# Layer b's prompt compression moved between the units of its projection: one core, float32

## The chip, the cores and the metric

The kernel runs on one core of a Trainium2 chip, in float32. The metric is device time in microseconds (us), the median of the runs. TensorE multiplies, VectorE and ScalarE read what it leaves in its eight banks, GpSimd (POOL in the profile) does small steps between tiles in on-chip memory, and SyncE (SP) issues all the transfers (DMAs) in the order of its own program.

## What is computed

One inference step of two layers for a prompt of 512 tokens and for 8 sequences of 4 new tokens. Layer b is a sparse attention with a compressed branch. The part that the change moves is the compression of the prompt's keys and values:

```python
def compress_rows(x, pe, w1, w2):            # x [N, Tk, KH, Dh], blocks of 32 rows, every 16 rows
    chunks = x[:, :n_chunk * CMP_STRIDE].reshape(N, n_chunk, CMP_STRIDE, KV_HEADS_B, HEAD_DIM)
    w1r = w1.reshape(CMP_RATIO, CMP_STRIDE, HEAD_DIM, CMP_HIDDEN)
    proj = jnp.einsum('ncjkd,rjde->rncke', chunks, w1r)
    hid = jnp.einsum('jd,jde->e', pe, w1)
    for r in range(CMP_RATIO):
        hid = hid + proj[r, :, r:r + n_cmp]
    return jnp.einsum('ncke,ed->nckd', jax.nn.silu(hid), w2)
# in layer b:
    q_c, q_r, rows, wrows, gates, z = project_b(rms_norm(x, norm_g), w_in, q_gain, k_gain, pos)
    k_cmp = rms_norm(compress_rows(rows[:, :, 0], pe[0], w1[0], w2[0]), k_gain)
    v_cmp = compress_rows(rows[:, :, 1], pe[1], w1[1], w2[1])
```

For the prompt there are 31 compressed tokens for each of four key/value heads. The attention that follows needs them.

## The kernel before

Layer b (`layer_b`) runs its stages one after the other; each is a block at whose end all engines meet. `project_b_stage` multiplies the normed input with the input weights, `compress_prompt_stage` makes the compressed keys and values of the prompt, `attend_b_stage` is the prompt's attention, `sample_b_stage` does the eight sequences and the output.

**Projection.** The weights come in eight chunks of columns (`cols`, L1194 and on): two of queries, three of keys and values, then one with gates and gate columns z (chunk 5, 304 columns), one of z (chunk 6, 512) and one of z (chunk 7, 256). Each chunk has five units: four tiles of 128 tokens and the sample tile (t = 4) with its 32 rows. So there are 40 units, 0 to 39, and 30 to 34 are chunk 6, 35 to 39 chunk 7. In a unit TensorE makes eight steps (L1351; four products in each for the sample tile, L1348) into one of three banks. ScalarE then reads the bank: for chunks 5 to 7 it makes gates and z (L1418, L1423, L1412). VectorE and GpSimd have work only with the units 0 to 24.

Chunks 0 to 6 take turns in the two halves of one buffer (`region`), so chunk 5 lies in the second half and chunk 6 in the first; chunk 7 has a place of its own. The pages of the prompt's rows (`pages0`) lie in the second half and the first compression weights (`w1`, 2 MB) in the first. So the pages may be loaded once chunk 5 is multiplied, and `w1` once chunk 6 is.

**SyncE's program** issues, at the end of each of the chunks 0 to 5, the weights of the chunk after the next and two copies from cache to output (L1251, L1252, issued at L231). Behind chunk 5 there are only the two copies. Then come the loads of four pages, which read back the rows that the stage has stored (L1280), and a small store of gates (L1282). It waits for the end of chunk 6 and runs `load_compress_weights`: `w1` in four transfers (L1768), the second weights `w2` (L1769), the position rows (L1770) and twice the key gains (L1772). Eight small loads of gates follow (L1289), and the stage waits until they have landed (L1292).

**Compression** (class `Compress`, with its own copy for the sample sequences). For the prompt there are eight turns: each is two transposes of page columns into one bank (L1598), from which VectorE and ScalarE each copy a half (`copy_out`, L1678, L1680). The next turn waits for both copies. Then 16 hidden products for keys and 16 for values (L1613; the trace shows each float32 product, other than a transpose, as two records, so x32 for each set), each set followed by a silu on ScalarE (L1689); token products (L1628); for the keys squares on ScalarE, a sum on VectorE, the root on GpSimd (L1721, L1723) and the scaling on VectorE (L1740); then the keys are turned (L1638) and kept. The 32 products of the position rows with `w1` (L2589, here called bias products) give the silu its bias, through a copy, a small turn (L2594) and another copy (L2624). In the stage before, the sample tile's z is turned at its start (L2580).

Of the kernel before, what the change touches and what calls it, by code (L numbers as in the profile page):

```python
# [8 lines left out]
ACT = mybir.ActivationFunctionType  # L9
F32 = mybir.dt.float32  # L10
# [3 lines left out]
P = 128  # L14
# [42 lines left out]
def constants():  # L57
# [61 lines left out]
    for name, a in parts.items():  # L119
# [8 lines left out]
            "pa_w0", "pa_w1", "pb_w0", "pb_w1", "pb_w_last", "cmp_w", "cp_pages0", "cs_pages0", "cs_pages1", "oa_w", "ob_w"]  # L128
# [1053 lines left out]
def project_b_stage(S, hT, W, QP, KT, ROWS, WINR, Z, GATES, T_rows, T_z, T, weights, pages0):  # L1182
# [11 lines left out]
    for c in range(NC):  # L1194
        for t in range(TILES + 1):
            u = Unit()
            u.c, u.t, u.g, u.v = c, t, 0, len(units)
            u.s = t == TILES
            u.q, u.kv = c < 2, 2 <= c < 5
            u.qk = u.q or u.kv  # L1200
            u.i = u.v if u.qk else u.v - 25
            u.heads = (2 if u.s else 8) if u.q else (2 if u.s else 4)
            u.R = 2 * NS if u.s and u.kv else P
            u.ri = u.i if c < 2 else u.i - 5
            units.append(u)
    qk_units = units[:25]
    with ExitStack() as ctx:
# [3 lines left out]
        tabs = sb("tables", [P, 2, 2, TILES + 1, DH])  # L1211
        sq = sb("squares", [P, 512])
        ss, rstd = sb("square_sum", [P, 2, 8]), sb("rstd", [P, 2, 8])
        ms = sb("mean_square", [P, 8])
        normed = sb("normed", [P, 2, 512])
        straight = sb("straight", [P, 512])
        swapped = sb("swapped", [P, 512])
# [14 lines left out]
        TP, TR = S.banks[3:5], S.banks[5:7]  # L1232
        with S.block() as block:
            @block.sync
            def _(sp):
# [48 lines left out]
                load_compress_weights(S, sp, weights)  # L1284
# [10 lines left out]
            def _(pe):  # L1295
# [18 lines left out]

                def weight_rows(u, k):
# [15 lines left out]
                for u in units:  # L1331
# [3 lines left out]
                    if u.t == 0 and u.c == NC - 1:  # L1335
                        pe.wait_ge(s_w_last, 16)
                    elif u.t == 0:
# [24 lines left out]
                    if u.v >= LAG and (units[u.v - LAG].q or units[u.v - LAG].c in (3, 4)):  # L1362
                        turn(units[u.v - LAG])

            @block.scalar
            def _(act):
# [23 lines left out]
                for u in units:  # L1390
# [45 lines left out]
                    if u.v >= LAG and (units[u.v - LAG].q or units[u.v - LAG].c in (3, 4)):  # L1436
                        evacuate(units[u.v - LAG])

            @block.gpsimd
            def _(pool):  # L1440
                nc.gpsimd.memset(T.q[:, :, :, :, :, :, :], 0.0).then_inc(s_zero, 1)
                for u in qk_units:
# [28 lines left out]
                    if u.q:  # L1471
# [4 lines left out]
                        for k2 in range(2):  # L1476
                            nc.gpsimd.tensor_tensor(plain[:, i % 3, 0:DH * H].rearrange("p (g k d) -> p k g d", g=G, d=DH)[:, k2],
                                                    n3[:, G * k2:G * (k2 + 1), :], gain, ALU.mult).then_inc(s_pl, 1)

            @block.vector  # L1480
            def _(dve):
# [63 lines left out]
                dve.wait_ge(s_q, 8 * NB)  # L1545


class Compress:
# [12 lines left out]
    def __init__(self, S, pfx, items, weights, pages, s_pg, landed, KC_T, VC, banks, ctx):  # L1561
        def sb(name, shape):
            return ctx.enter_context(S.nc.sbuf_tensor(pfx + name, shape, F32))
# [197 lines left out]
def load_compress_weights(S, sp, weights):  # L1761

    A, s_w = S.dram, S.lasting_sem("cmp_w")
    w1, w2, pe_rows, _, _, gains, _ = weights
# [4 lines left out]
    sp.dma_start(w2[:, :, :], A["b_cmp_w2"][0].rearrange("v e d -> e v d")).then_inc(s_w, 16)  # L1769
    sp.dma_start(pe_rows[:, :], A["b_cmp_pe"][0].rearrange("v (m a) d -> (v m) (a d)", a=2)).then_inc(s_w, 16)  # L1770
    for i in range(2):
        sp.dma_start(gains[:, i, :], A["b_k_norm"].broadcast_to((P, DH))).then_inc(s_w, 16)  # L1772
# [788 lines left out]
def compress_prompt_stage(S, KC_P, VC_P, weights, pages, T_z, T):  # L2561

    nc = S.nc
    s_pg = [S.lasting_sem("cp_pages0")]
    w1, _, pe_rows, peT, pe_hid, gains, gain = weights
    s_zt, s_pet, s_petc, s_ph, s_phc, s_pht, s_pre = (
        S.sem("pp_" + n) for n in ("z_turned", "turned", "copied", "hidden", "hidden_copied", "hidden_turned", "hidden_done"))
    ZB, PB, HB_ = S.banks[3:6]

    def landed(pe, it, s_pg):  # L2570
        pe.wait_ge(s_pg[0], 16 * (SEQ // PAGE))
    with ExitStack() as ctx:
        hid_rows = ctx.enter_context(nc.sbuf_tensor("pp_hidden_rows", [2 * NS, HID], F32))
        C = Compress(S, "cp_", [2], weights, [pages], s_pg, landed, KC_P, VC_P, (S.banks[0], S.banks[1], S.banks[2]), ctx)
        with S.block() as block:
            @block.tensor
            def _(pe):
                ident = S.const("ident")
                for j in range(2):
                    ins = nc.tensor.transpose(ZB[:, j * P:(j + 1) * P], T_z[:, j * P:(j + 1) * P], ident)  # L2580
                ins.then_inc(s_zt, 1)
                pe.wait_ge(S.lasting_sem("cmp_w"), 16 * 8)
                nc.tensor.transpose(PB[:, 0:32], pe_rows[:, :], ident[0:32, 0:32])
                nc.tensor.transpose(PB[:, 128:256], gains[:, :, :].rearrange("p a d -> p (a d)"), ident).then_inc(s_pet, 1)
                C.pe_step(pe, 0)
                pe.wait_ge(s_petc, 2)
                for rm in range(16):
                    for kv in range(2):
                        ins = nc.tensor.matmul(HB_[kv * NS:(kv + 1) * NS, 0:HID], peT[:, 16 * kv + rm:16 * kv + rm + 1].broadcast_to((P, NS)),  # L2589
# [146 lines left out]
```

## Time and profile before

| | us |
|---|---|
| time, median of 3 runs (1255.56 to 1257.34) | 1255.86 |
| the profiled execution's own time | 1254.82 |
| its span, first to last instruction | 1252.7 |
| TensorE busy in the span | 1181.5 |
| compression stage, last product of projection to first of the attention | 30 |

The page lists busy time of each engine, then the span in 40 slices of 31.3 us, in tenths. PEclk is the granted clock of TensorE, 9 for full speed (2.4 GHz), 5 for half (1.2 GHz). In the timeline a bracket gives the idle time of the engine just before, and what ended it; PEq is TensorE's sequencer, mostly a barrier. A matmul's end is modelled, so consecutive ones overlap a little.

### The profile page before, as it was taken

To read this page: it belongs to the slowest core of one execution; us is meant where nothing else is said; L and a number is where in the kernel's file an instruction comes from. 1 tells how busy PE (TensorE), PEld (TensorE's weight loads), DVE (VectorE), ACT (ScalarE), POOL (GpSimd) and SP (SyncE) were. 2 spreads that over 40 slices of the span, in tenths; PEclk is the share of its full clock that TensorE was granted. 3 is DMA by queue.
4 is the path that set the end of the run, shared out by engine and by line. 5 is a ranking of instruction groups with operands and counts; after the bars stand their busy time and mean duration, and the time that the engine had idled before them with its cause. 6 is when DMAs were issued, how large, how long until landed. Compare 5 with 4: busy or idle time off the path is not lost. (4 is left out here: it accounts for less than half of the span.)

```text
span 1252.7 us, 20991 instructions
## 1 busy us (share of the span) xinstructions
PE 1181.5 (94%) x7934; PEld 770.3 (61%) x7934; DVE 460.7 (37%) x1205; ACT 394.9 (32%) x920; POOL 302.3 (24%) x418
## 2 busy tenths in 40 slices
PE   7999999999899999799999987999988989998998
PEld 4675676677677863355445566555557768686653
DVE  2333333000355731344124004666652353636411
ACT  4111111111466520322113224666652233424200
POOL 0666665000000000077233002554530000000000
PEclk9999999999999999999999989999998989999999
DMA  7333344584120898146578944201008746554801
GB/s 265 135 135 134 144 168 169 190 291 139 63 91 1 328 389 308 37 168 231 205 265 316 303 74 137 62 12 59 2 22 215 200 112 198 160 174 125 213 22 50
DMA packets 89021, 197.61 MB, mean 158 GB/s; under 512 B 9898, under 2 KB 41562, under 8 KB 87770
## 3 DMA queue, kind: packets, MB, share of 16 engines
q1 hardware_dynamic: 88922, 196.27, 47.4%
q8 instruction: 64, 1.05, 0.4%
q14 instruction: 35, 0.29, 0.1%
HBM read 185.56 MB, written 73.28 MB: 207 GB/s over the span
## 5 line engine op out<-in xcount | busy, mean ns | idle before, releaser
L464 PE MATMUL bank<-region,la_hT 128*128 128x512 f32 x640 | 283.5, 599 | 0.0
L464 PEld LDWEIGHTS bank<-region,la_hT 128*128 128x128 f32 x640 | 173.0, 275 | 93.5 <-issue 44.0
L1351 PE MATMUL bank<-region,lb_oT 128*128 128x512 f32 (+1 forms) x448 | 185.2, 569 | 0.4 <-DVE lb_oT L268 0.4
L1351 PEld LDWEIGHTS bank<-region,lb_oT 128*128 128x128 f32 x448 | 83.5, 190 | 88.4 <-issue 83.9
L1613 PE MATMUL bank<-cs_chunks_turned,region 128*128 128x252 f32 x512 | 122.9, 386 | 8.2 <-ACT cs_hidden L1689 7.4
L1613 PEld LDWEIGHTS bank<-cs_chunks_turned,region 128*128 128x128 f32 x512 | 94.7, 194 | 22.0 <-issue 9.5
L1678 DVE COPY cs_chunks_turned<-bank 64x512 f32<-64x512 f32 x64 | 43.7, 684 | 83.8 <-PE bank L1598 83.6
L1680 ACT ACTIVATE cs_chunks_turned<-bank 64x512 f32<-64x512 f32 x64 | 38.0, 593 | 108.8 <-PE bank L1598 108.7
L540 POOL TENSOR_TENSOR pa_swapped<-pa_normed,pa_tables 128x256 f32<-128x256 f32 (+1 forms) x60 | 50.2, 855 | 69.0 <-DVE pa_normed L555 69.0
L2020 POOL TENSOR_SCALAR ab_probs<-ab_probs,ab_rec,lb_gates 128x128 f32<-128x128 f32 (+3 forms) x96 | 58.4, 625 | 33.4 <-DVE ab_rec L2066 33.3
L495 ACT ACTIVATE pa_squares<-bank 128x512 f32<-128x512 f32 (+1 forms) x30 | 16.0, 533 | 155.3 <-PE bank L464 147.7
L1721 POOL TENSOR_SCALAR cs_ms<-cs_ss 63x4 f32<-63x4 f32 x8 | 1.5, 188 | 226.2 <-DVE cs_ss L1732 226.2
L2348 PE MATMUL bank<-region,lb_oT 128*128 128x512 f32 x128 | 55.9, 595 | 0.0
L1915 PE MATMUL bank<-lb_kT,lb_qp 64*128 64x512 f32 (+3 forms) x256 | 53.1, 491 | 1.5 <-PEq L164 1.2
L1990 ACT ACTIVATE ab_probs<-ab_probs,ab_low 128x128 f32<-128x128 f32 (+3 forms) x96 | 52.5, 551 | 0.0
L745 POOL TENSOR_TENSOR la_z<-la_z,aa_rec 128x512 f32<-128x512 f32 x4 | 4.2, 1044 | 187.3 <-DVE aa_rec L760 187.3
L2052 DVE CUSTOM_DVE_ANT_0 ab_probs<-bank,consts 128x128 f32<-128x128 f32 (+3 forms) x96 | 43.0, 486 | 16.5 <-PE bank L1915 16.5
L1400 ACT ACTIVATE pb_squares<-bank 128x256 f32<-128x256 f32 (+3 forms) x25 | 10.8, 430 | 118.8 <-PE bank L1351 113.8
L547 DVE TENSOR_REDUCE pa_square_sum<-pa_squares 128x8 f32<-128x512 f32 (+1 forms) x30 | 18.1, 604 | 75.9 <-ACT pa_squares L495 75.9
L530 POOL TENSOR_TENSOR pa_rstd<-pa_mean_square,consts 128x8 f32<-128x8 f32 (+1 forms) x30 | 43.5, 1451 | 2.5
L1867 ACT ACTIVATE region<-bank 128x512 f32<-128x512 f32 (+3 forms) x64 | 27.8, 434 | 47.0 <-PE bank L1926 46.7
L2348 PEld LDWEIGHTS bank<-region,lb_oT 128*128 128x128 f32 x128 | 24.0, 190 | 30.2 <-issue 30.2
(340 smaller groups left out, 1800.9 us busy)
## 6 DMA issues: line engine op xcount, KB each, us to landing
region<-in_a_w_in SPq DMA_DIRECT2D x9, 2048.0 KB, 8.0
out_new_dil_s<-in_cache_dil SPq DMA_DIRECT2D x8, 2032.0 KB, 13.5
region<-in_b_w_in SPq DMA_DIRECT2D x6, 2048.0 KB, 8.4
region<-in_cache_dil SPq DMA_DIRECT2D x11, 1024.0 KB, 14.1
sa_cache<-in_cache_dil SPq DMA_DIRECT2D x9, 1024.0 KB, 11.1
lb_qp<-in_cache_nsa_paged SPq DMA_DIRECT2D x32, 256.0 KB, 4.4
region<-in_cache_nsa_paged SPq DMA_DIRECT2D x32, 256.0 KB, 4.3
sb_sel_keys<-in_cache_nsa_paged SPq DMA_DIRECT2D x64, 128.0 KB, 3.5
```

Source lines behind the costliest of these rows:

```text
L464: ins = nc.tensor.matmul(U[u.v % 3][:, :], permuted(hT[:, k, :], u.g, u.t), W[:, u.c % 2, k, :], start=(k == 0), stop=(k == KC - 1))
L530: nc.gpsimd.tensor_tensor(rstd[:, i % 2, 0:H], ms[:, 0:H], S.const("half_power")[:, 0:H], ALU.pow).then_inc(s_rstd, 1)
L540: nc.gpsimd.tensor_tensor(o3[:, :, lo:lo + HALF], n3[:, :, HALF - lo:DH - lo], tab, ALU.mult).then_inc(s_sw, 1)
L1351: ins = nc.tensor.matmul(U[u.v % 3][:, 0:n], hT[:, k, u.t * P:(u.t + 1) * P], weight_rows(u, k), start=(k == 0), stop=(k == KC - 1))
L1613: ins = nc.tensor.matmul(self.hid_bank[:, 0:KVH * nb], self.w1[:, kv, off, mm, :], self.chunksT[:, y % 2, :, mm, off:off + nb], start=(rm ...
L1678: nc.vector.tensor_copy(dst, src).then_inc(self.s_ev[0], 1)
L1680: nc.scalar.activation(dst, src, ACT.Copy).then_inc(self.s_ev[1], 1)
L1915: nc.tensor.matmul(SC[u][:, 0:b.N], QP[b.j][part, 1, g, own_q], KT[part, 1 if b.win else 0, b.j, 0:b.N], start=True, stop=True).then_inc(s ...
L1990: nc.scalar.activation(slots[i][:, 0:b.N], slots[i][:, 0:b.N], ACT.Exp, bias=low[:, i:i + 1], scale=-1.0, accum_out=den[:, i:i + 1]).then_ ...
L2020: nc.gpsimd.tensor_scalar(slots[i][:, 0:b.N], slots[i][:, 0:b.N], rec[:, i:i + 1], GATES[:, b.t, at:at + 1], ALU.mult, ALU.mult).then_inc( ...
L2052: nc.vector.tensor_tensor_reduce(slots[i][:, 0:b.N], SC[u][:, 0:b.N], S.const("causal")[:, (TILES - 1 - b.t) * P:], -SCALE, 3e38, ALU.add, ...
L2348: ins = nc.tensor.matmul(B[6 + v % 2][:, :], oT[:, k, t * P:(t + 1) * P], W_out[:, k, half * 512:half * 512 + 512], start=(k == 0), stop=( ...
```

## The change

The stage `compress_prompt_stage` is gone; its work goes into `project_b_stage`. From unit 30 on (`START`), TensorE calls `compress(i)` behind unit 30 + i: turn 0 behind unit 31, one more behind each unit, the small turns behind unit 36, the bias products, turn 7 and the keys' hidden products behind unit 37, the values' hidden products and the keys' tokens behind unit 38. The values' tokens and the turn of the keys come behind the last unit. In chunk 7 the sample tile is now the first unit. ScalarE's and VectorE's parts are put into their programs at the same places. The loads are split: the four small ones now come before the pages, and `w1` alone stays behind chunk 6. The tiles of the compression take the memory of projection tiles that are done with (`work`, `later`). The core of the diff:

```diff
-        for t in range(TILES + 1):
+        for t in range(TILES + 1) if c < NC - 1 else (TILES, *range(TILES)):
...
+        def landed(pe, it, s_pg):
+            pe.wait_ge(s_pg[0], 16 * (SEQ // PAGE))
+        C = Compress(S, "cp_", [2], weights, [pages], [S.lasting_sem("cp_pages0")], landed, KC_P, VC_P,
+                     (S.banks[3], S.banks[4], S.banks[5]), ctx, make=later)
+        START = len(units) - 10
...
                 sp.wait_ge(s_u, 5 * (NC - 2))
                 sp.wait_ge(S.s_rows_out, 16 * TILES)
+                load_small_weights(S, sp, weights)
                 back = A["new_rows_p"][0, 0].rearrange("(b p a) s h d -> b p a (s h d)", a=2, p=64)
                 for b in range(SEQ // PAGE):
                     lo = 64 * (b % 2)
-                    sp.dma_start(pages0[lo:lo + 64, b // 2, :, :], back[b, :, :, 0:512]).then_inc(S.lasting_sem("cp_pages0"), 16)
+                    sp.dma_start(pages[b // 2][lo:lo + 64, :, :], back[b, :, :, 0:512]).then_inc(S.lasting_sem("cp_pages0"), 16)
                 sp.wait_ge(s_lin, 5)
                 sp.dma_start(A["scratch_gates"], GATES[0:NS, TILES, :]).then_inc(s_gs, 16)
                 sp.wait_ge(s_u, 5 * (NC - 1))
-                load_compress_weights(S, sp, weights)
+                load_hidden_weights(S, sp, weights)
...
+                def compress(i):
+                    if 1 <= i < 8:
+                        C.turn(pe, i - 1)
+                    if i == 6:
+                        for j in range(2):
+                            ins = nc.tensor.transpose(HB_[:, j * P:(j + 1) * P], T_z[:, j * P:(j + 1) * P], ident)
+                        ins.then_inc(s_zt, 1)
+                        pe.wait_ge(S.lasting_sem("cmp_small"), 64)
+                        nc.tensor.transpose(SIDE[:, 256:288], pe_rows[:, :], ident[0:32, 0:32])
+                        nc.tensor.transpose(SIDE[:, 384:512], k_gains[:, :, :].rearrange("p a d -> p (a d)"), ident).then_inc(s_pet, 1)
+                    if i == 7:
+                        pe.wait_ge(s_petc, 2)
+                        pe.wait_ge(s_zc, 1)
+                        pe.wait_ge(S.lasting_sem("cmp_w"), 64)
+                        for rm in range(16):
+                            for kv in range(2):
+                                at = 16 * kv + rm
+                                ins = nc.tensor.matmul(HB_[kv * NS:(kv + 1) * NS, 0:HID], peT[:, at:at + 1].broadcast_to((P, NS)),
+                                                       w1[:, kv, rm // 8, rm % 8, :], start=(rm == 0), stop=(rm == 15),
+                                                       skip_group_check=True)
+                        ins.then_inc(s_ph, 1)
+                        C.turn(pe, 7)
+                        for quarter in range(4):
+                            C.hidden(pe, 0, quarter)
+                        pe.wait_ge(s_phc, 1)
+                        nc.tensor.transpose(SIDE[:, 288:288 + 2 * NS], hid_rows[:, :], ident[0:2 * NS, 0:2 * NS]).then_inc(s_pht, 1)
+                    if i == 8:
+                        for quarter in range(4):
+                            C.hidden(pe, 1, quarter)
+                        C.tokens(pe, 0)
+
+                def ending(i):
+                    if i == 0:
+                        C.tokens(pe, 1)
+                    else:
+                        C.turn_keys(pe, 0)
...
+                    if u.v >= START:
+                        compress(u.v - START)
+                for i in range(2):
+                    ending(i)
...
+                    i = u.v - START
+                    if 1 <= i < 8:
+                        C.copy_out(act, i - 1, 1)
+                    if i == 6:
+                        act.wait_ge(s_zt, 1)
+                        nc.scalar.activation(T.zT[:, :], HB_[:, 0:2 * P], ACT.Copy).then_inc(s_zc, 1)
+                    if i == 7:
+                        C.copy_out(act, 7, 1)
+                        act.wait_ge(s_pre, 1)
+                        C.silu(act, 0)
+                    if i == 8:
+                        C.silu(act, 1)
+                        C.act_finish(act, 0)
+                C.act_finish(act, 1)
...
-def load_compress_weights(S, sp, weights):
+def load_small_weights(S, sp, weights):
+
+    A, s_w = S.dram, S.lasting_sem("cmp_small")
+    _, w2, pe_rows, _, _, gains, _ = weights
+    sp.dma_start(w2[:, :, :], A["b_cmp_w2"][0].rearrange("v e d -> e v d")).then_inc(s_w, 16)
+    sp.dma_start(pe_rows[:, :], A["b_cmp_pe"][0].rearrange("v (m a) d -> (v m) (a d)", a=2)).then_inc(s_w, 16)
+    for i in range(2):
+        sp.dma_start(gains[:, i, :], A["b_k_norm"].broadcast_to((P, DH))).then_inc(s_w, 16)
+
+
+def load_hidden_weights(S, sp, weights):
...
     for kv in range(2):
         for a in range(2):
             src = A["b_cmp_w1"][0, kv].rearrange("(m a) d e -> a d m e", a=2)[a]
             sp.dma_start(w1[a * DH:(a + 1) * DH, kv, :, :, :].rearrange("p r m e -> p (r m) e"), src).then_inc(s_w, 16)
```

VectorE's program gets the eight copies, the copies for the bias and the three steps of the keys behind its last step of projection; GpSimd's gets its two small steps.

## Rows read from the trace of the kernel before

**Rows 1.** The page: busy time by engine, granted clock in 40 slices.
```profile
PE 1181.5 (94%) x7934; PEld 770.3 (61%) x7934; DVE 460.7 (37%) x1205; ACT 394.9 (32%) x920; POOL 302.3 (24%) x418
...
PEclk9999999999999999999999989999998989999999
```

**Rows 2.** Busy by stretch: PE, PEld, DVE, ACT, POOL; clock, DMA share, GB/s.
```profile
692.80:721.90 29.10, 29.10 (x145) 13.70 (x144) 0.00 (x0) 6.35 (x12) 0.00 (x0) 1.00 0.89 291
...
739.00:772.00 33.00, 21.93 (x191) 17.04 (x179) 6.83 (x22) 6.50 (x15) 2.45 (x4) 0.79 0.10 33
```

**Rows 3.** Timeline of TensorE, 724 to 772 us: start, us, line, operation, count [idle].
```profile
724.10 14.08 PE L1351 MATMUL bank<-pb_plain_and_rotated,lb_oT 128*128 128x256 f32 x64
738.11 1.10 PE L1348 MATMUL bank<-pb_plain_and_rotated,lb_oT 128*32 128x64 f32 x64
743.05 0.66 PE L2580 MATMUL bank<-consts,lb_s_z 128*128 128x128 f32 x2 [3.84 <-PEq L164]
...
748.38 5.21 PE L2589 MATMUL bank<-region,lb_peT 128*32 128x128 f32 x64
...
754.51 0.38 PE L1598 MATMUL bank<-consts,region 128*128 128x128 f32 x2
754.73 1.05 PE L1613 MATMUL bank<-cp_chunks_turned,region 128*128 128x124 f32 x8
...
759.41 3.81 PE L1613 MATMUL bank<-cp_chunks_turned,region 128*128 128x124 f32 x32 [0.99 <-ACT cp_hidden L1689]
...
766.58 0.61 PE L1628 MATMUL bank<-lb_w,cp_hidden 128*31 128x64 f32 x8 [2.80 <-DVE cp_keys L1740]
...
769.21 2.08 PE L1915 MATMUL bank<-lb_kT,lb_qp 64*128 64x512 f32 x4 [1.20 <-PEq L164]
```

**Rows 4.** Timeline of ScalarE, chunk 6: its read of units 31 and 32.
```profile
708.59 0.84 ACT L1423 ACTIVATE lb_z<-bank,pb_x_rstd 128x256 f32<-128x256 f32 x2 [6.03 <-PE bank L1351]
715.46 0.84 ACT L1423 ACTIVATE lb_z<-bank,pb_x_rstd 128x256 f32<-128x256 f32 x2 [6.03 <-PE bank L1351]
```

**Rows 5.** Timeline of SyncE's issues, 694 to 745 us.
```profile
695.28 0.61 SPq L231 DMA_DIRECT2D out_new_dil_s<-in_cache_dil  x1
695.99 3.40 SPq L1280 DMA_DIRECT2D region<-out_new_rows_p  x4
...
724.23 5.13 SPq L1768 DMA_DIRECT2D region<-in_b_cmp_w  x4
729.40 2.66 SPq L1769 DMA_DIRECT2D lb_w<-in_b_cmp_w  x1
...
733.72 5.11 SPq L1289 DMA_DIRECT2D lb_s_gates<-scratch_gates  x8
```

**Rows 6.** By line, issue to landing: last two copies, pages, w1, gains.
```profile
DMA to landing us min/median/max: 10.9/17.0/23.1
...
L1280 SPq DMA_DIRECT2D region<-out_new_rows_p x4: 603/622/1413, 696.0 to 698.8; - x4
DMA to landing us min/median/max: 21.7/22.2/22.6
...
L1768 SPq DMA_DIRECT2D region<-in_b_cmp_w x4: 620/764/2489, 724.2 to 726.9; - x4
DMA to landing us min/median/max: 5.3/8.1/10.8
...
L1772 SPq DMA_DIRECT2D lb_k_gains<-in_b_k_norm x2: 423/428/432, 732.8 to 733.2; - x2
DMA to landing us min/median/max: 5.6/5.6/5.7
```

**Rows 7.** Busy by microsecond, columns as in rows 2: the granted clock.
```profile
741.00:742.00 1.00, 0.00 (x0) 0.00 (x0) 0.00 (x0) 0.00 (x0) 0.00 (x0) 0.65 0.00 0
...
751.00:752.00 1.00, 1.00 (x16) 0.92 (x14) 0.00 (x0) 0.00 (x0) 0.00 (x0) 0.73 0.00 0
...
772.00:773.00 1.00, 1.00 (x8) 0.67 (x4) 1.00 (x3) 0.97 (x3) 0.00 (x0) 0.99 0.00 0
```

More of the change, by code:

```diff
@@ L1210, in project_b_stage, with later @@
         gains = sb("gains", [P, 2, DH])
-        tabs = sb("tables", [P, 2, 2, TILES + 1, DH])
-        sq = sb("squares", [P, 512])
+        work = sb("work", [P, 3840])
+        tabs = work[:, 0:1280].rearrange("p (i w t d) -> p i w t d", i=2, w=2, t=TILES + 1)
+        normed = work[:, 1280:2304].rearrange("p (i e) -> p i e", i=2)
+        straight, swapped, sq = (work[:, at:at + 512] for at in (2304, 2816, 3328))
         ss, rstd = sb("square_sum", [P, 2, 8]), sb("rstd", [P, 2, 8])
         ms = sb("mean_square", [P, 8])
-        normed = sb("normed", [P, 2, 512])
-        straight = sb("straight", [P, 512])
-        swapped = sb("swapped", [P, 512])
+        used = [0]
+        def later(shape):
+            n = int(np.prod(shape[1:]))
+            flat = work[0:shape[0], used[0]:used[0] + n]
+            used[0] += n
+            assert used[0] <= 3840
+            if len(shape) == 2:
+                return flat
+            names = "abcd"[:len(shape) - 1]
+            return flat.rearrange(f"p ({' '.join(names)}) -> p {' '.join(names)}", **dict(zip(names, shape[1:])))
         both = sb("plain_and_rotated", [P, 6, 512])
@@ L1232, in project_b_stage @@
         TP, TR = S.banks[3:5], S.banks[5:7]
+        w1, _, pe_rows, peT, pe_hid, k_gains, k_gain = weights
+        s_zt, s_zc, s_pet, s_petc, s_ph, s_phc, s_pht, s_pre = (
+            S.sem("pp_" + n) for n in ("z_turned", "z_copied", "turned", "copied", "hidden", "hidden_copied", "hidden_turned", "hidden_done"))
+        HB_, SIDE = S.banks[6:8]
+        def landed(pe, it, s_pg):
+            pe.wait_ge(s_pg[0], 16 * (SEQ // PAGE))
+        C = Compress(S, "cp_", [2], weights, [pages], [S.lasting_sem("cp_pages0")], landed, KC_P, VC_P,
+                     (S.banks[3], S.banks[4], S.banks[5]), ctx, make=later)
+        hid_rows = later([2 * NS, HID])
+        START = len(units) - 10
         with S.block() as block:
@@ L1478, in _ @@
                                                     n3[:, G * k2:G * (k2 + 1), :], gain, ALU.mult).then_inc(s_pl, 1)
+                C.pool_program(pool)
             @block.vector
@@ L1545, in _, with __init__ @@
                 dve.wait_ge(s_q, 8 * NB)
+                for x in range(6):
+                    C.copy_out(dve, x, 0)
+                dve.wait_ge(s_pet, 1)
+                nc.vector.tensor_copy(peT[:, :], SIDE[:, 256:288]).then_inc(s_petc, 1)
+                nc.vector.tensor_copy(k_gain[:, :], SIDE[:, 384:385]).then_inc(s_petc, 1)
+                C.copy_out(dve, 6, 0)
+                dve.wait_ge(s_ph, 1)
+                nc.vector.tensor_copy(hid_rows[:, :], HB_[0:2 * NS, 0:HID]).then_inc(s_phc, 1)
+                C.copy_out(dve, 7, 0)
+                dve.wait_ge(s_pht, 1)
+                nc.vector.tensor_copy(pe_hid[:, :], SIDE[:, 288:288 + 2 * NS:NS]).then_inc(s_pre, 1)
+                C.key_squares(dve, 0)
+                C.key_scale(dve, 0)
+                C.keep(dve, 0)
 class Compress:
-    def __init__(self, S, pfx, items, weights, pages, s_pg, landed, KC_T, VC, banks, ctx):
+    def __init__(self, S, pfx, items, weights, pages, s_pg, landed, KC_T, VC, banks, ctx, make=None):
         def sb(name, shape):
+            if make:
+                return make(shape)
             return ctx.enter_context(S.nc.sbuf_tensor(pfx + name, shape, F32))
```

80 lines of the change are left out of this document (7 added, 73 removed).

## The prediction

> **What bounds the kernel now.** I read the page's list of engine shares first. TensorE is busy 94% of the span [rows 1], so outside a few places only less TensorE work, or less waiting of TensorE, can shorten the kernel. The slices of the granted clock then show where it waits: the first dip below 9 is slice 24, 752 to 783 us, and it spills from the slice before [rows 1]. The busy table by stretch makes it precise. From 692.8 to 721.9 us, the end of chunk 5 and the four tiles of chunk 6, TensorE is busy all 29.10 us and the DMA engines 0.89 of the time. From 739 to 772 us, the stage that compresses the prompt's keys and values, TensorE is busy 21.93 of 33.00 us at a mean clock of 0.79 [rows 2]. So about 11 us of waiting and some us of low clock are to be had there, and the stretch into which the work goes has no free TensorE time but a crowded DMA queue. That second fact is what decides.
>
> The timeline of TensorE gives the stage's pieces [rows 3]. Projection ends at about 739.2 us, the first turn starts at 743.05, released by the barrier 3.84 us later. The bias products run 748.38 to 753.5, the second half of the hidden products starts at 759.41 and takes 3.81, the tokens of the values wait 2.80 us for the scaled keys and start at 766.58, and the next stage starts at 769.21. The clock rows say that the granted clock began to fall within the microsecond from 741, after TensorE had stood since 739.2, and was back at full only from about 751.7 us, 3.4 us after the dense bias products began. In the next stage it was low again at its start and back at 772.0, 2.8 us after the first product [rows 7].
>
> **The change part by part.** All times are differences to the profiled execution (1254.82 us, span 1252.7). The median of the three runs, 1255.86 us, is 1.04 above it, and I add the differences to the median.
>
> *1. The pages.* The change asks for the first turn right behind unit 31, the second unit of chunk 6. ScalarE reads a unit as it ends, so the unit that ScalarE starts at 708.59 is unit 31, and unit 32 is the one at 715.46; a unit takes 6.87 us [rows 4]. TensorE thus stands at its wait for all four pages from 708.5 us. SyncE issues the pages from 695.99, right behind a copy of a cache of which nothing is needed soon, issued at 695.28 [rows 5]. That copy lands 23.1 us after issue, and the pages, in the same queue, 21.7 to 22.6 us after theirs; the last was issued at 698.8, so all are there at 721.4 us [rows 6]. In the kernel before nothing waited for them, since the stage began 20 us later. In the new one SyncE also issues four small loads (products' second weights, position rows, two gains) before the pages. They took 4.3 us to issue (729.40 to 733.72) [rows 5], so the pages are issued up to 4.3 us later. What that does to the landing is not shown; the bounds are 0 and 4.3 us. I take 1.2: the last of these small loads landed at 733.2 + 5.7 = 738.9, against 726.9 + 10.8 = 737.7 for the large load ahead of them [rows 6], and it is the queue's backlog, not the issue, that sets the pages' landing. So the pages are there at 722.6 us, and TensorE stands **14.1 us** (12.9 to 17.2). Behind this wait on TensorE are all remaining units; ScalarE and VectorE wait for the turn, and SyncE's load of the first weights for the end of chunk 6.
>
> A page of the Trainium skill would make this wait vanish: "DMA: Bandwidth & Descriptors", section "Anatomy of one DMA", fits one transfer as 2.0 us plus its bytes at 436 GB/s, an estimate of 2.6 us for a page of 256 KB. By it the pages would land before they are wanted. The trace has 22 us where the page's fit has 2.6, so the trace does not agree, and the measurement decides.
>
> *2. The clock after it.* A stop of 3.8 us was enough to bring the clock to half [rows 3, 7], so this one is. It comes back 2.8 us (next stage) or 3.4 us (bias products) after dense work resumes, 8.7 us after the first, sparse, turn at 743.05 [rows 3, 7]. Here whole units follow at once, so I take 3.0 us at half rate, **1.5 us** lost (1.4 to 4.4).
>
> *3. Turns 0 to 3 in chunk 6.* A pair of transposes between other products takes 0.22 us of TensorE (754.51 to 754.73) [rows 3]. Four are **0.9 us**. Their copies on ScalarE and VectorE lie beside the 6.87 us of a unit, in which ScalarE stands idle for 6.03 [rows 4]. If that cover were gone, each turn would wait for its copy about as the second hidden products waited for ScalarE, 0.99 us [rows 3], 4 us in all.
>
> *4. From the end of chunk 6 on.* Before, this end is at 724.10 (unit 34 ends and chunk 7 starts) and the next stage's first product at 769.21: 45.1 us [rows 3]. After, counted from the same end: the sample unit, now first, 0.9 (it started at 738.11 and took 1.10 with the tail of the last product), turn 4 0.2, a unit of chunk 7 3.5 (14.0 us for four, 724.10 to 738.11), turn 5 and four small turns 0.65 (three pairs at 0.22), another unit 3.5, turn 6 0.2, together 8.95 us [rows 3]. There TensorE wants the first weights. They are issued at the end of chunk 6 as before, 724.23, and the last lands at 737.7, 13.6 us after that end [rows 5, 6]. So there is a **second stop of 4.65 us**. The small loads stood behind these in the queue, so taking them away doesn't help. After such a stop the clock is low again, and the bias products, 5.2 us before with 3.4 of them at half [rows 3, 7], take 4.0 (bounds 2.7 and 5.2). Then turn 7 0.2, first hidden products 3.75 (as the second: 3.81 with the tail of the last), one small turn 0.2, a unit 3.5, second hidden products 3.75, tokens 0.5 (0.61 with the tail), the last unit 3.5 [rows 3]. Sum so far 13.6 + 4.0 + 0.2 + 3.75 + 0.2 + 3.5 + 3.75 + 0.5 + 3.5 = 33.0. The last unit covers the chain through squares, sum, root and scaling, which before held TensorE for 2.80 us. The tail is unchanged: 766.58 to 769.21, 2.6 us [rows 3]. Total 35.6 against 45.1: **minus 9.5 us**, in which the 3.84 us at the old barrier are contained. That wait was SyncE's: its eight small gate loads end at 738.83 and must land [rows 5]. After the change they still follow the first weights, but end some 15 us behind chunk 6, well within 35.6; the cover is the moved work itself.
>
> *5. The next stage's start.* Its first score tile took 2.08 us for four products at half clock [rows 3], where full clock would take about half. TensorE is now busy up to the tail, so I count **minus 0.9 us** (bounds minus 1.0 and 0). Memory views, allocation and the order of chunk 7 change no instruction's size; the four copies that SyncE has in flight are the same. I count them as nothing.
>
> **Sum:** 14.1 + 1.5 + 0.9 - 9.5 - 0.9 = **+6.1 us**: 1254.82 becomes 1260.9, and the median 1255.86 becomes **1262.0 us**.
>
> **The rivals.** *Pages in time (faster).* If the backlog doesn't hold them, and they land as the first of the large loads did in an empty queue, 5.3 us after issue [rows 6], the last would be there at about 708.4 us and terms 1 and 2 vanish: 0.9 - 9.5 - 0.9 = -9.5, 1246.4 us. The point from which it decides is a stop of about 8 us, pages at 716.5. Against it stand the four landings themselves and the DMA share of 0.89 in that stretch [rows 2, 6]; for it only that a copy of a cache might have been served beside the pages. Chance 0.08. (The fit of the page of the Trainium skill named under 1 would lead to this case.)
>
> *The small loads count in full (deeper).* If the landing moves with the issue, 4.3 instead of 1.2, pages at 725.7, and with a clock that comes back late (2.9 more), the time is 1265 to 1268. For it: the four pages' landings follow their issue at almost constant 22 us [rows 6]. Chance 0.17.
>
> *No second stop.* If the first weights come by the time they are wanted, 4.65 us and the low clock under the bias products (1.3) go: 1256.0, no change. Against it: 13.6 against 8.95 us, both from rows. It also covers that the change hides the stage's waits but the units' other work absorbs part of the first stop. Chance 0.05.
>
> **How the numbers follow.** The forecast, two stops that cost more than the stage's waits did, has 0.70. Its own range is 1259 to 1266, from the bounds of the landing, the bias products and the next stage's clock. With the deeper case I give 1257.5 to 1267. A measurement of this kernel can tell about 0.2% (2.5 us) from no change. Slower by more: 0.87 (forecast and deeper case); within: 0.05; faster: 0.08.
>
> **What would show it.** In the new profile TensorE should stand from 708.5 to about 722.6 us before the first turn, released by the pages' loads, with the clock at half when it resumes. A second stop of 4 to 5 us should lie before the bias products, released by the first weights. Between the last unit and the next stage's first product should lie about 2.6 us in place of 30. The forecast is wrong if the first stop is under 8 us, or if a wait between units (for a copy by ScalarE or VectorE) shows up beside the two.

## The result, and the profile after

| | before | after |
|---|---|---|
| median of the runs, us | 1256.47 (1255.56 to 1257.34, 5 runs) | 1268.12 (1264.99 to 1271.03, 5 runs) |
| the profiled execution, us | 1254.82 | 1266.0 |
| its span, us | 1252.7 | 1264.2 |
| first product of chunk 6 to first of the attention, us | 74.65 | 86.26 |

The ratio is 1.0083, with an interval from 1.0064 to 1.0102: slower by 0.8%, or 10.4 us on a time of 1255.86. The forecast of +6.1 had the sign and the two stops. It was some 4 to 5 us too small: 1255.86 times the ratio is 1266.3, near the upper end of the range. The two medians of the table by themselves differ by 11.7 us (a ratio of 1.0093, inside the interval), and the median after is 1.1 us beyond the range.

The page of the kernel after, for [rows 1]: its span, the shares of the engines and the granted clock by slice.

```profile
span 1264.2 us, 20968 instructions
PE 1181.6 (93%) x7934; PEld 770.0 (61%) x7934; DVE 460.6 (36%) x1205; ACT 394.5 (31%) x920; POOL 301.5 (24%) x418
...
PEclk9999999999999999899999799999998989999999
```

TensorE's work is what it was, 1181.6 against 1181.5 us; the span is 11.5 us longer, all of it waiting. The dip of the granted clock has moved and is deeper. Before, it is an 8 in the 24th slice, 720 to 752 us (the prediction put that slice one too late, at 752 to 783; no number rests on it). After, it is a 7 in the 23rd, 695 to 727 us, where the first stop lies. The 8 in the 17th, near 506 us, is far ahead of the change.

The busy table over one stretch in each kernel, from the first product of chunk 6 to the first of the attention: bounds and length, then busy time (and instructions) of PE, PEld, DVE, ACT, POOL, then clock, DMA share, GB/s. First before, then after.

```profile
694.55:769.20 74.65, 63.60 (x425) 42.51 (x424) 5.14 (x15) 14.55 (x38) 1.21 (x3) 0.93 0.50 131
```

```profile
695.84:782.10 86.26, 63.69 (x426) 43.17 (x424) 5.14 (x16) 14.54 (x38) 1.23 (x3) 0.88 0.42 113
```

Equal work of TensorE, 11.6 us more time. This stretch is the measure for the experiments too, since chunk 6 does not start at the same moment in two profiles: it is 1.3 us later here, though the programs are alike up to that point, and that 1.3 is no part of the change.

Where the 11.6 us lie is seen in the timeline of TensorE after, which answers to [rows 3]: start, length, line, operation, count, and in brackets the idle time in front with what ended it.

```profile
695.84 14.00 PE L1413 MATMUL bank<-region,lb_oT 128*128 128x512 f32 x32
725.66 0.69 PE L1695 MATMUL bank<-consts,region 128*128 128x128 f32 x2 [15.82 <-DMA region<-out_new_rows_p]
726.15 8.43 PE L1413 MATMUL bank<-region,lb_oT 128*128 128x512 f32 x16
734.42 0.38 PE L1695 MATMUL bank<-consts,region 128*128 128x128 f32 x2
734.63 7.03 PE L1413 MATMUL bank<-region,lb_oT 128*128 128x512 f32 x16
...
743.70 0.44 PE L1695 MATMUL bank<-consts,region 128*128 128x128 f32 x2
744.07 1.10 PE L1410 MATMUL bank<-pb_plain_and_rotated,lb_oT 128*32 128x64 f32 x64
746.22 0.41 PE L1695 MATMUL bank<-consts,region 128*128 128x128 f32 x2 [1.05 <-ACT pb_work L1777]
...
754.25 0.38 PE L1695 MATMUL bank<-consts,region 128*128 128x128 f32 x2
758.39 5.35 PE L1357 MATMUL bank<-region,lb_peT 128*32 128x128 f32 x64 [3.76 <-DMA region<-in_b_cmp_w]
763.67 0.44 PE L1695 MATMUL bank<-consts,region 128*128 128x128 f32 x2
...
779.24 0.63 PE L1725 MATMUL bank<-lb_w,pb_work 128*31 128x64 f32 x8
...
782.10 6.12 PE L2017 MATMUL bank<-lb_kT,lb_qp 64*128 64x512 f32 x24 [1.39 <-PEq L164]
```

Turn 0 is asked for right behind unit 31 and waits 15.82 us for the pages: the first stop. The unit behind it takes 8.43 us where the next takes 7.03, with the granted clock at 0.50 to 0.52 from 725 to 729 us. Turn 4, at 746.22, waits 1.05 us for ScalarE, and the bias products 3.76 us for the first weights: the second stop. The end of chunk 6 moves from 29.55 us behind its start (724.10 less 694.55) to 47.86 us, +18.3. From that end to the attention are 38.4 us in place of 45.1, -6.7. Together that is the 11.6. From the attention's first product to the end of the span are 482.1 us against 483.5, -1.4, and 11.6 - 1.4 + 1.3 of drift is the 11.5 of the spans.

SyncE's issues in the kernel after, for [rows 5], and, by line, time of one issue (least, median, most, ns), moments of the issues and time to landing, for [rows 6]:

```profile
696.57 0.63 SPq L231 DMA_DIRECT2D out_new_dil_s<-in_cache_dil  x1
697.30 0.61 SPq L1862 DMA_DIRECT2D lb_w<-in_b_cmp_w  x1
...
698.58 1.64 SPq L1865 DMA_DIRECT2D lb_k_gains<-in_b_k_norm  x2
700.26 9.19 SPq L1304 DMA_DIRECT2D region<-out_new_rows_p  x4
...
743.83 5.09 SPq L1874 DMA_DIRECT2D region<-in_b_cmp_w  x4
```

```profile
DMA to landing us min/median/max: 10.8/16.3/21.7
...
L1304 SPq DMA_DIRECT2D region<-out_new_rows_p x4: 557/612/6930, 700.3 to 702.5; - x4
DMA to landing us min/median/max: 21.8/22.4/23.1
...
DMA to landing us min/median/max: 20.7/21.6/22.5
...
L1874 SPq DMA_DIRECT2D region<-in_b_cmp_w x4: 621/980/2384, 743.8 to 746.5; - x4
DMA to landing us min/median/max: 5.3/8.5/11.7
```

The first landing row is that of the copies, the third that of the gains. The pages are issued 4.3 us later than before (700.26 against 695.99), of which 1.3 is the drift and 3.0 the small loads in front of them, and take as long to land, 22.4 us in the median; the last is there at 702.5 + 23.1 = 725.6. A gain of 32 KB, which now stands behind the copies in the same queue, took 22.5 us. Before, behind the first weights, it took 5.7 [rows 6]. The first weights land at 746.5 + 11.7 = 758.2, 14.5 us behind the end of chunk 6.

### The profile page after: what moved, and what is told of

The parts are those of the page before. It is cut to its first block and busy times, and to the rows that moved or that the text cites. A ratio compares the mean times of both kernels' runs of the same rounds, so it can differ in the third digit from the quotient of the medians.

```text
span 1264.2 us, 20968 instructions
## 1 busy us (share of the span) xinstructions
PE 1181.6 (93%) x7934; PEld 770.0 (61%) x7934; DVE 460.6 (36%) x1205; ACT 394.5 (31%) x920; POOL 301.5 (24%) x418
## 3 DMA queue, kind: packets, MB, share of 16 engines
q8 instruction: 64, 1.05, 0.4%
## 5 line engine op out<-in xcount | busy, mean ns | idle before, releaser
L1466 ACT ACTIVATE pb_work<-bank 128x256 f32<-128x256 f32 (+3 forms) x25 | 10.7, 430 | 118.9 <-PE bank L1413 113.8
## 6 DMA issues: line engine op xcount, KB each, us to landing
region<-in_cache_dil SPq DMA_DIRECT2D x11, 1024.0 KB, 14.1
```

## The experiments

My theory: the first stop comes from what stands ahead of the pages in SyncE's queue, the two copies above all, the small loads for the rest; the second from placing the bias products ahead of the first weights' landing. One rival was that the stop is the pages' own (the rows must be read back, whatever is ahead of them), so that moving the copies buys nothing. Another was that the gain of such a move would come from the copies' new place, not from the stop. The third was that the old stage's loss was in one wait that can be had without the move. The kernels and what they gave; a ratio is against runs of the kernel before on the same chip. The last two kernels were run once each.

| kernel | median, us | ratio (interval) | stretch, us |
|---|---|---|---|
| before | | | 74.65 |
| after | 1268.12 | 1.0083 (1.0064 to 1.0102) | 86.26 |
| small loads behind the pages | 1265.33 | 1.0068 (1.0047 to 1.0089) | 83.04 |
| copies behind the loads | 1247.45 | 0.9930 (0.9910 to 0.9951) | 69.78 |
| first weights' products one unit later | 1262.60 | 1.0053 (1.0036 to 1.0070) | 81.33 |
| copies behind, and products later | 1246.08 | 0.9911 (0.9886 to 0.9936) | 64.28 |
| before, loads split alone | 1253.88 | 0.9970 (0.9955 to 0.9984) | 71.16 |
| before, copies behind alone | 1257.07 | 1.0005 (0.9994 to 1.0017) | 75.34 |
| 16 filling products in the first stop | 1266.36 | | 84.35 |
| 19 filling products in the first stop | 1263.09 | | 84.12 |

**The small loads behind the pages.** From the kernel after:

```diff
-                load_small_weights(S, sp, weights)
                 back = A["new_rows_p"][0, 0].rearrange("(b p a) s h d -> b p a (s h d)", a=2, p=64)
                 for b in range(SEQ // PAGE):
                     lo = 64 * (b % 2)
                     sp.dma_start(pages[b // 2][lo:lo + 64, :, :], ...)
+                load_small_weights(S, sp, weights)
```

> The changed kernel with one edit: the four pages are issued before the four small loads. Theory (TensorE's loss is its wait for the pages, and the small loads in front count with some 3 us, as the last page landed at 725.6 us in place of 721.4, 1.3 us of which the kernel was late anyway): the first stop shrinks from 15.8 us to about 12.9, and the time falls by about 3 us against the changed kernel, to about 1263 to 1265. Rival (only the backlog of the copy counts, the small loads with 1.2 us as in the prediction): about 1 us. Rival (the page loads' issue, which took 9.2 us, is what delays them): the stop stays at 15 to 16 us.

TensorE's timeline of this kernel, the first turn; and SyncE's issues:

```profile
722.24 0.69 PE L1695 MATMUL bank<-consts,region 128*128 128x128 f32 x2 [12.51 <-DMA region<-out_new_rows_p]
```

```profile
697.17 3.06 SPq L1303 DMA_DIRECT2D region<-out_new_rows_p  x4
...
701.76 7.14 SPq L1865 DMA_DIRECT2D lb_k_gains<-in_b_k_norm  x2
```

The first stop is 12.51 us in place of 15.82, from the same start (chunk 6 at 695.73 against 695.84). The pages' issue moved by 3.1 us (697.17 against 700.26): the loads count in full. The stretch is 3.2 us shorter, and 12.5 us of stop remain, which the small loads do not explain. The ratios' intervals overlap, so the price of the loads rests on timelines, not on the medians. It is not the same in every profile. In the kernel with the products one unit later, which has the loads in front, they took 2.22 us to issue (696.58 to 698.80), and its first stop is 14.69 us, 2.2 longer than here. So the four small loads cost 2.2 to 3.3 us, about the time of their issue. The rival of a long issue falls too: the four pages took 9.19 us to issue in the kernel after and 3.06 here, and they still land 20.7 to 23.0 us after it.

**The copies behind the loads.** The two copies that SyncE issues at the end of chunk 5 go behind the pages and the store of gates:

```diff
-                        copy_kept(S, sp, 3, [c])
-                        copy_kept(S, sp, 2, [c])
+                        if c < 5:
+                            copy_kept(S, sp, 3, [c])
+                            copy_kept(S, sp, 2, [c])
...
                 sp.dma_start(A["scratch_gates"], GATES[0:NS, TILES, :]).then_inc(s_gs, 16)
+                copy_kept(S, sp, 3, [5])
+                copy_kept(S, sp, 2, [5])
                 sp.wait_ge(s_u, 5 * (NC - 1))
```

> The changed kernel with one edit: the two copies from cache to output behind chunk 5 are issued after the small loads, the pages and the store of gates, not before them. Theory (the copies' backlog in SyncE's queue holds the pages): the pages land some 5 to 8 us after their issue, the first stop of 15.8 us and the 1.4 us of half clock behind it go, and the time is 1248 to 1251, faster than the kernel before by 6 to 8 us. Rival (steps put between the units cost by themselves, through copies, turns and order, and the pages are only one of several waits): the first stop shrinks, but other waits take its place and the time stays at or above the kernel before, 1256 or more. Rival (the pages are late because they read back rows that were just stored, whatever stands ahead of them): the stop stays above 10 us.

TensorE's timeline of this kernel, and the landing of its pages:

```profile
694.60 14.00 PE L1416 MATMUL bank<-region,lb_oT 128*128 128x512 f32 x32
708.44 0.38 PE L1698 MATMUL bank<-consts,region 128*128 128x128 f32 x2
708.66 7.03 PE L1416 MATMUL bank<-region,lb_oT 128*128 128x512 f32 x16
...
739.66 6.35 PE L1360 MATMUL bank<-region,lb_peT 128*32 128x128 f32 x64 [3.93 <-DMA region<-in_b_cmp_w]
```

```profile
L1305 SPq DMA_DIRECT2D region<-out_new_rows_p x4: 598/624/982, 697.4 to 699.7; - x4
DMA to landing us min/median/max: 6.5/7.1/8.4
```

The first stop is gone, with no bracket before turn 0, and so is the long unit behind it. The pages land 6.5 to 8.4 us after issue, with the small loads still ahead of them, and are there at 708.1, just in time. The stretch falls by 16.5 us; the stop and the clock behind it were 15.8 + 1.4, and the bias products take 1.0 more here. With 1247.45 us this kernel is 0.7% faster than before. So the pages' 22 us were the copies' place in the queue, and not the reading back of stored rows. Behind the pages the copies do not hold them: here they are issued at 701.6 and 702.4, while pages are still under way, and the last page lands 8.4 us after its issue. How the pages would fare with the copies in another queue, no run shows. The Trainium skill says in "DMA: Bandwidth & Descriptors", section "Queues, rings and completion order", that each DMA engine takes the descriptors of one queue in the order of its ring; the two sets of landings, 22.4 and 7.1 us in the median, agree with it.

Not all of the win is located. The ratio stands for 6 to 11 us less than before, the stretch for 4.9. In the profiles another 2.2 lie behind the attention's first product (481.3 against 483.5 us to the end of the span), a part that scatters by more than that from profile to profile.

**The control: the copies moved in the kernel before.** The same edit on the kernel before, to see whether the copies' new place is worth something by itself.

> The kernel before with the other edit alone: the two copies behind chunk 5 are issued after the pages and the store of gates. A control for the run of the changed kernel with the copies behind the pages. Theory (in the kernel before nothing waits for the pages, they landed 20 us ahead of their first use): no change within 0.2%, and the gain of that other run is the removed stop, not the copies' place as such. Rival (these copies slow the projection or the stage by themselves): faster by several us here too.

The pages land 7.2 to 7.9 us after their issue here too, in place of 21.7 to 22.6. The ratio is 1.0005 (0.9994 to 1.0017) and the stretch 75.34 us: no change. The gain of the move lies in the pages that something waits for, and only the changed kernel waits for them that early.

**The first weights' products one unit later.** From the kernel after: what TensorE and ScalarE do behind unit 37 goes behind unit 38, and what they did behind unit 38 behind unit 39.

```diff
-                    if i == 7:
+                    if i == 8:
                         pe.wait_ge(s_petc, 2)
...
-                    if i == 8:
+                    if i == 9:
+                        C.tokens(pe, 0)
                         for quarter in range(4):
                             C.hidden(pe, 1, quarter)
-                        C.tokens(pe, 0)
```

> The changed kernel with everything that needs the first weights one unit later: bias products, turn 7 and the keys' hidden products behind unit 38, the keys' tokens and then the values' hidden products behind the last unit. Theory (the second stop, 3.8 us, is the landing of these weights, 14.5 us after the end of chunk 6, and a unit of 3.5 us covers it): the stop shrinks to under 0.5 us, the bias products take about 3 us in place of 5.35 at most, the tail grows by the second silu (about 0.6 us); 3 to 5 us less than the changed kernel, 1263 to 1265. Rival (the work in the tail loses its cover, the chain of the keys is no longer hidden): gain and loss cancel within 1 us.

TensorE's timeline of this kernel:

```profile
757.39 3.69 PE L1357 MATMUL bank<-region,lb_peT 128*32 128x128 f32 x64 [0.27 <-DMA region<-in_b_cmp_w]
...
773.65 0.63 PE L1725 MATMUL bank<-lb_w,pb_work 128*31 128x64 f32 x8 [0.45 <-ACT pb_work L1786]
```

The second stop shrinks from 3.76 to 0.27 us and the bias products from 5.35 to 3.69, their time at full clock; a new wait of 0.45 us comes in front of the values' tokens, which have lost their cover. The stretch is 4.9 us shorter: 3.5 of stop, 1.7 of clock, less 0.45, and the first stop of this profile was 14.69, 1.1 less, with a slower unit behind it (9.28 us, +0.85). The second stop was placement alone.

**Both edits.**

> Both edits, copies behind the pages and the first weights' work one unit later. Theory: both stops go, 1244 to 1247, faster than the kernel before by 9 to 12 us. Rival (interleaving costs by itself): 1253 or more. If only the second stop stays, because the copies now stand in front of the first weights in SyncE's queue: 1249 to 1252.

The stretch is 64.28 us, 10.4 less than before, with TensorE busy 60.47 of it at clock 1.00, and the median is 1246.08. The stretch says 5.5 us more than with the copies alone; the medians differ by 1.4 and their intervals overlap. This profile began chunk 6 at 698.38, 3.8 us later than that of before, for reasons that lie ahead of the change. That this kernel beats the one with the copies moved alone is therefore not settled. That both beat the kernel before is.

**The kernel before with the loads split.** The four small loads go ahead of the pages, as in the change; the compression stays a stage of its own, and its bias products wait for the first weights alone.

```diff
                 sp.wait_ge(S.s_rows_out, 16 * TILES)
+                load_small_weights(S, sp, weights)
...
                 sp.wait_ge(s_u, 5 * (NC - 1))
-                load_compress_weights(S, sp, weights)
+                load_hidden_weights(S, sp, weights)
...
-                pe.wait_ge(S.lasting_sem("cmp_w"), 16 * 8)
+                pe.wait_ge(S.lasting_sem("cmp_small"), 64)
...
                 pe.wait_ge(s_petc, 2)
+                pe.wait_ge(S.lasting_sem("cmp_w"), 64)
```

> The kernel before with one part of the change alone: the four small loads are issued before the pages, so that behind chunk 6 SyncE issues only the first weights and then the gate loads. The compression stays a stage of its own. Theory (the 3.84 us at the barrier ahead of the old stage are SyncE's, whose eight gate loads end 4.3 us earlier without the small loads before them): the stage begins about 3 us earlier, when SyncE's last gate load has landed or the first weights have, and the time falls by 2 to 3 us, to about 1253. Rival (the barrier costs that much by itself, or the first weights' landing at 737.7 us and their bias products are the bound): less than 1 us.

TensorE's timeline of this kernel, where the old stage begins:

```profile
740.88 0.41 PE L2586 MATMUL bank<-consts,lb_s_z 128*128 128x128 f32 x2 [1.78 <-PEq L164]
```

The barrier costs 1.78 in place of 3.84 us, since SyncE reaches its last loads earlier; TensorE's busy time in the stretch falls from 63.60 to 62.17 us, as the mean clock rises from 0.93 to 0.97. That is 2.1 + 1.4 of the 3.5 by which the stretch is shorter, and the ratio is 0.9970 (0.9955 to 0.9984). So of the 6.7 us that the change won behind chunk 6, an edit of SyncE's order, with the waits split to match, has 3.5, without any stop in chunk 6: nothing waits for the pages before 740.

**The first stop filled.** To tell the wait from the clock behind it, products that nothing reads are put into the stop; they add work, and the wait for the pages stays.

```diff
                 def compress(i):
+                    if i == 1:
+                        for d in range(16):
+                            nc.tensor.matmul(SIDE[:, :], hT[:, d % KC, 0:P], hT[:, d % KC, 0:512], start=True, stop=True)
                     if 1 <= i < 8:
```

> The changed kernel with 16 products of 128 x 512 without use (into a bank that is free there) in the first stop, ahead of turn 0, about 13.7 us of TensorE's time. Its output is the reference's. Theory (the stop costs its length and then some 1.4 us more, because the unit behind it runs at half clock at first): the pages still end the stop at the same time, the unit behind turn 0 takes 7.0 us in place of 8.4, and from chunk 6's start to the attention's first product it is 1 to 2 us shorter than 86.3 us, as far as the pages land alike. Rival (the longer unit has another cause than the clock): it stays at 8.4 us.

TensorE's timeline of this kernel, and its busy table by microsecond (columns as in the stretch table):

```profile
709.93 13.90 PE L1343 MATMUL bank<-lb_oT 128*128 128x512 f32 x32
725.75 0.60 PE L1698 MATMUL bank<-consts,region 128*128 128x128 f32 x2 [1.92 <-DMA region<-out_new_rows_p]
726.14 8.60 PE L1416 MATMUL bank<-region,lb_oT 128*128 128x512 f32 x16
```

```profile
724.00:725.00 1.00, 0.00 (x0) 0.00 (x0) 0.00 (x0) 0.00 (x0) 0.00 (x0) 1.00 0.37 80
726.00:727.00 1.00, 1.00 (x4) 0.48 (x3) 0.42 (x1) 0.38 (x1) 0.00 (x0) 0.50 0.00 0
```

The expected 7.03 us for the unit behind did not come: 1.92 us of standing were left, and the clock fell to 0.50 all the same, after TensorE had started again (0.94 in the microsecond in between). The turn came at 725.75, as in the kernel after, so the busy TensorE neither held up nor sped up the pages. On the clock the run decided nothing, so three more products were added:

> As the run with 16 products without use in the first stop, but 19 of them, about 16.5 us, so that no idle time is left before turn 0 (with 16 the stop was still 1.92 us long, the granted clock fell behind it all the same, and the unit behind turn 0 took 8.60 us). Its output is the reference's. Theory (the longer unit is the half clock that follows an idle TensorE): the stop is gone, the granted clock stays at 1.00 from 710 to 735 us and the unit takes 7.0 us. Rival (the unit behind turn 0 is long for another reason, for instance that it starts behind a wait for a load): 8.4 to 8.6 us again.

```profile
708.42 16.47 PE L1343 MATMUL bank<-lb_oT 128*128 128x512 f32 x38
724.73 0.38 PE L1698 MATMUL bank<-consts,region 128*128 128x128 f32 x2
724.95 7.03 PE L1416 MATMUL bank<-region,lb_oT 128*128 128x512 f32 x16
```

That is TensorE's timeline with 19. Without a stop the unit takes 7.03 us again, at a clock of 1.00. So the 1.4 us are the clock's, and they follow from standing, as far as one profile of each kernel can show it.

## Why the prediction was right or wrong

**The first stop** was forecast at 14.1 us and is 15.82, inside its bounds. That it would come, at whose hands and from where its 22 us come was right, and the copies' move shows it. The step that failed is the share of the small loads: "I take 1.2" of the 4.3 us by which the pages' issue moves. The landing moved by 725.7 - 721.4 = 4.3 us, of which 1.3 is the drift and 3.0 the loads. With the loads behind the pages 2.2 to 3.3 us came back. I had argued that a small load behind a large one adds 1.2 us, from a queue that was empty behind it. Here every load in the queue, large or small, landed about 20 to 23 us after its issue, so a later issue was a later landing. The rival with the loads in full, 0.17, had this right, and for the reason it gave: the landings before follow their issue at almost constant 22 us. Its size is partly luck. It took 4.3 us for the loads, as they issued before, with one issue of 2.66 us among them [rows 5]. Here they took 3.0, and the drift made up the rest of its landing at 725.7. Its other half, a clock that comes back late here, did not come: **the clock behind the stop** cost 1.4 us for a forecast of 1.5.

The DMA engines were hardly used while the small loads were under way. The busy table of the kernel after, where the last column but one is the DMA share (a transfer counts in the microsecond in which its packets start, so a share above 1 runs on into the next):

```profile
712.00:713.00 1.00, 0.00 (x0) 0.00 (x0) 0.00 (x0) 0.00 (x0) 0.00 (x0) 0.50 1.87 590
...
717.00:718.00 1.00, 0.00 (x0) 0.00 (x0) 0.00 (x0) 0.00 (x0) 0.00 (x0) 0.50 0.10 23
```

The share is 1.87 at 712, the end of the copies, and 0.10 at 717, when the gains (landed by 721.6) and the pages were still to come. A share of 0.89 over the whole stretch [rows 2] did not show that. What the queue did in those microseconds is open.

**The turns** were forecast at 0.9 us. The first three cost about 1.1 (18.3 less 15.82 and 1.40); the fourth stands at the end of chunk 6, ahead of the second stop. The cover that I named, a unit of 6.87 us, is not there for turn 3's copies: the sample unit between turn 3 and turn 4 takes 0.9 us, and ScalarE has other reads and copies of sample tiles first. That is the wait of 1.05 us, of the size given for a lost cover (0.99). The forecast named such a wait as what would make it wrong. It lies ahead of the second stop, which is set by a landing, so I take it to be absorbed there; no run took it away by itself.

**From the end of chunk 6** the forecast was 35.6 us, and 38.4 are measured. This is the larger miss, in four terms. The bias products start 14.7 us after that end, not 13.6, since the weights land 0.9 later behind it than before (14.5). They take 5.35 us, not 4.0: I had the clock falling during the stop and coming back early in the products. It fell only after they had begun, as the busy table shows:

```profile
757.00:758.00 1.00, 0.00 (x0) 0.00 (x0) 0.00 (x0) 0.00 (x0) 0.00 (x0) 1.00 0.23 9
...
759.00:760.00 1.00, 1.00 (x21) 1.00 (x18) 0.00 (x0) 0.00 (x0) 0.00 (x0) 0.84 0.00 0
760.00:761.00 1.00, 1.00 (x13) 1.00 (x11) 0.00 (x0) 0.00 (x0) 0.00 (x0) 0.50 0.00 0
...
763.00:764.00 1.00, 1.00 (x15) 0.80 (x12) 0.22 (x1) 0.00 (x0) 0.00 (x0) 0.95 0.00 0
```

Full clock at 757 while TensorE stands, half at 760 while it works, back at 763. The units and products from there to the last unit's end were 15.6 us for 15.4, and the tail 2.86 for 2.6. The sum is 1.1 + 1.3 + 0.2 + 0.3 = 2.9 us; the measured difference is 2.8. The second stop itself shows as 3.76 and not 4.65 us because TensorE comes to it 2.0 us later than forecast, 1.05 of it the wait for ScalarE, and the products start only 1.1 later.

**The attention's start** won 1.0 us for a forecast of 0.9: from its first product to the first transposes behind it are 6.05 us (782.10 to 788.15) in place of 7.08 (769.21 to 776.29), with the clock at 1.00 from the beginning, where it was 0.50 before. The other 0.4 of the 1.4 lie further on and are within the scatter of that part.

Term by term against +6.1: the stop 1.7, the clock -0.1, the turns 0.2, the part behind chunk 6 2.8, the attention -0.5, and 1.3 us of drift ahead of chunk 6 make 5.4, and 6.1 + 5.4 = 11.5. The mechanism of the two stops held. The share of the small loads and the bias products, with the landing they wait for, were mis-sized, all to the same side, and the cover of turn 4 was not there.

**The rivals.** Pages in time: refuted as the change stands, 15.8 us of stop where 8 decides. It is what the kernel is once the copies are moved: 1247.45 us measured, 1246.4 worked out. That these are so close is partly luck: in that profile the part behind chunk 6 wins 5.5 us and not 9.5, and the span is 7.0 us shorter. The Trainium skill's fit in "DMA: Bandwidth & Descriptors", "Anatomy of one DMA", is given for transfers that GpSimd issues, and the pages are SyncE's, so the 2.6 us were a rough estimate. They are still some 4 us short of the 6.5 us of the first page there, but far nearer to it than to the 22 us. No second stop: refuted, and shown to be one unit's placement.

## What to carry to other kernels

When work is moved to an earlier place, look up when the data it needs land, not when they are issued: a load that nobody waited for can be 15 us late without a trace of it in the waits. Then look at what stands ahead of it in its queue. Here two copies that nobody awaits, put behind the awaited loads, turned +0.8% into -0.7%, and four small loads ahead of the pages cost 2.2 to 3.3 us. Where a wait is on SyncE's order, try that order alone first, as half of the win behind chunk 6 was there without moving any work.

## What the runs showed of the hardware

The clock's fall was not always where I looked for it. In the first stop it came while TensorE stood (0.50 at 712 us). Behind the second stop of 3.76 us it came after work had resumed, and so it did even behind 1.92 us of standing in the kernel with 16 filling products. The loss behind stops of nearly one length was not constant either: the bias products took 3.69 us behind 3.61 (16 filling products), 5.07 behind 3.24 (19), 5.35 behind 3.76 (after), 5.35 behind 3.93 (small loads behind), and 6.35 behind 3.93 (copies moved). In the last two the stop is equally long; the clock fell after work had resumed in the one (0.56 from 756 us, products from 755.06) and during the stop in the other (0.67 from 738, products from 739.66). A price for a low clock, taken from one profile, has that spread.

The start of chunk 6 scattered from 694.45 to 698.38 us over the profiles, with the same work ahead of it, and the part from the attention's first product to the end of the span from 481.3 to 486.7 us. A difference of two spans contains both; a stretch between two marks inside the kernel does not.
